# Eight tiles phase by phase, with rows parked in DRAM between phases

**Profiler page.** How to read it: one execution, slowest core, us unless ns; L and a number is a source line. 1 busy time by engine, 2 the same in 40 slices (tenths; PEclk the granted TensorE clock), 3 DMA queues, 4 the chain that set the end, 5 groups by cost and what they waited for, 6 DMA issues and landing times.

```text
span 3480.1 us, 48952 instructions; the slowest of 8 cores (3466.3 to 3480.1 us)
## 1 busy us (share of the span) xinstructions
PE 3028.9 (87%) x16050; PEld 1387.3 (40%) x16050; DVE 1404.6 (40%) x2881; ACT 979.2 (28%) x1951; POOL 613.4 (18%) x493
## 2 busy tenths in 40 slices
PE   3589955598999999797999999798999999798996
PEld 1233422244444444343444444343444444343443
DVE  1123445366223223756323223757323223756321
ACT  1102122143212222434312222433322222443211
POOL 1110111022010012233110012243111012233111
PEclk9789976899999999999999999999999999999998
DMA  9989999966455645656564645656465645556452
GB/s 186 171 176 205 191 170 167 154 162 151 148 175 163 207 150 164 144 156 149 156 206 159 208 149 164 146 155 162 146 210 168 208 145 167 143 163 154 150 183 103
DMA packets 507221, 577.07 MB, mean 166 GB/s; under 512 B 310960, under 2 KB 396576, under 8 KB 506976
## 3 DMA queue, kind: packets, MB, share of 16 engines
q1 hardware_dynamic: 398512, 490.44, 50.4%
q0 software_dynamic: 108464, 83.50, 16.2%
HBM read 523.59 MB, written 69.13 MB: 170 GB/s over the span
## 4 chain that ended last, share of the span: by engine, by line
PE 66%; DMA 10%; DVE 9%; issue 5%; SPq 4%; ACT 3%; POOL 1%; DVEq 0%; ACTq 0%; POOLq 0%
PE ps L482 41%; PE ps L539 17%; PE ps L640 3%; PE ps L781 3%; DVE smax L1113 2%; DVE ps L1111 2%; DMA PT<-Pb 2%; SPq L1471 2%; SPq L1479 1%; DMA xbuf<-xp 1%; DMA ring<-wsc 1%; DMA ring<-f1u 1%; ACT Pb L820 1%; DMA yp<-xbuf 1%; ACT Pb L879 1%
## 5 line engine op out<-in xcount | busy, mean ns | idle before, releaser
L482 PE MATMUL ps<-hT,ring 128*128 128x512 bf16 x7744 | 1769.4, 387 | 119.3 <-DVE hT L1008 51.9
L482 PEld LDWEIGHTS ps<-hT,ring 128*128 128x128 bf16 x7744 | 747.7, 99 | 1046.5 <-issue 219.3
L539 PE MATMUL ps<-ring,bufABC 128*128 128x512 bf16 x2816 | 616.9, 380 | 4.3 <-DMA ring<-wsc 4.3
L1088 DVE TENSOR_TENSOR bufABC<-ps,sgt 128x512 bf16<-128x512 f32 x352 | 240.6, 690 | 822.8 <-PE ps L482 777.7
L857 ACT ACTIVATE sgt<-ps 128x512 f32<-128x512 f32 x352 | 209.2, 595 | 991.6 <-PE ps L482 887.4
L539 PEld LDWEIGHTS ps<-ring,bufABC 128*128 128x128 bf16 x2816 | 274.1, 98 | 343.1 <-issue 18.1
L841 ACT ACTIVATE Pb<-ps 128x512 bf16<-128x512 f32 (+1 forms) x198 | 118.1, 597 | 745.7 <-PE ps L539 571.6
L1312 POOL TENSOR_SCALAR bufE<-bufE,rpost 128x1024 f32<-128x1024 f32 x28 | 48.6, 1736 | 1446.0 <-DVE rpost L1033 1446.0
L879 ACT ACTIVATE Pb<-ps,negm 128x256 bf16<-128x256 f32 (+2 forms) x544 | 207.7, 466 | 200.8 <-DVE negm L1116 107.0
L1111 DVE TENSOR_TENSOR ps<-ps,biasT 128x1024 f32<-128x1024 f32 (+2 forms) x136 | 160.8, 1182 | 84.9 <-PE ps L596 84.6
L1023 DVE TENSOR_TENSOR bufD<-ps,gb 128x512 f32<-128x512 f32 x64 | 44.2, 692 | 353.5 <-ACT Pb L841 352.0
(11 more groups left out here) (177 smaller groups left out, 1982.6 us busy)
## 6 DMA issues: line engine op xcount, KB each, us to landing
ring<-wsc SPq DMA_DIRECT2D x759, 512.0 KB, 4.1
wsc<-ring SPq DMA_DIRECT2D x33, 512.0 KB, 8.5
yp<-xbuf POOLq DMA_DIRECT2D x32, 512.0 KB, 7.4
xbuf<-xp POOLq DMA_DIRECT2D x7, 2048.0 KB, 14.6
wsc<-win POOLq DMA_DIRECT2D x17, 512.0 KB, 52.7
ring<-f1g POOLq DMA_DIRECT2D x11, 512.0 KB, 20.0
ring<-f1u POOLq DMA_DIRECT2D x11, 512.0 KB, 22.3
wsc<-f2g POOLq DMA_DIRECT2D x11, 512.0 KB, 42.4
```

The costliest lines, as they stand in the source:

```text
L482: ins = e.matmul(out=bank(k, b), lhsT=ring[:, slot, kc * 256 + lc * 128:kc * 256 + (lc + 1) * 128], rhs=rhs[:, kc, :], start=(kc == 0), st ...
L539: ins = e.matmul(out=bank(k, b)[0:rows(u), :], lhsT=lhsT, rhs=ring[:, sd, at + i * 512:at + (i + 1) * 512], start=(fc == 0), stop=(fc == 21))
L1088: e.tensor_tensor(out=act[:, fc, :], in0=bank(k, (fc % 2) * 2 + 1), in1=sgt[:, fc % 2, :], op=ALU.mult).then_inc(S["act"], up("act", k, fc))
```

**Starting point.**

| | before |
|---|---|
| lowest, median and highest of three runs | 3483.18, 3738.87, 3761.75 us |
| profiled execution | 3481.69 us |
| span of its slowest core | 3480.1 us |
| TensorE matmul busy | 3028.9 us (87%) |
| VectorE, ScalarE, GpSimd busy | 1404.6, 979.2, 613.4 us |
| moved by DMA | 577.07 MB, mean 166 GB/s |
| mean granted clock, core 0 to core 7 | 0.945 to 0.948 |

**Reference program.**

```python
def layer_forward(x, mixer, ...):
    x = x + 0.5 * rms_norm(swiglu(rms_norm(x, norm_g[0]), f1_g, f1_u, f1_d), norm_g[1])
    h = rms_norm(x, norm_g[2])
    q, k, v, u, gv, ga, gb = jnp.split(h @ w_in, SPLIT_POINTS, axis=-1)
    u = jax.nn.gelu(u, approximate=False)
    vn = layer_norm(jax.nn.gelu(gv, approximate=False), ln_g, ln_b)
    attn, gm, state = mixer(q, k, v, u, vn)
    merged = jax.nn.sigmoid(ga) * (attn @ w_ba) + jax.nn.sigmoid(gb) * (gm @ w_bg)
    x = x + rms_norm(merged @ w_o, norm_g[3])
    x = x + 0.5 * rms_norm(swiglu(rms_norm(x, norm_g[4]), f2_g, f2_u, f2_d), norm_g[5])
    return x, state
```

**Modification.** The order of the stages becomes F1 of tiles 0 to 7, M of tiles 0 to 7, and F2 of tiles 6, 7, 0 to 5. Where a half of `xbuf` passes to another tile after F1 or M, SyncE's queue stores the four blocks of rows to `xsc` in DRAM, waits for the stores, and loads the next tile's rows; this stands among the ring loads of the stage that follows. After F2 GpSimd's queue still stores the output and loads the next tile, now from `xsc`. A feed-forward whose next stage has such fresh rows squares them at step 9 of 11 and scales them at step 10, not at steps 6 and 8.

The 33 conversions of F2's weights are spread in GpSimd's program over stages 3 to 7. The set-up that TensorE did in one block in the first stage is cut into three steps there, and the eight bias products move to the second stage, two banks in turn.

```diff
+TILES = [(0, 1, 2, 3, 4, 5, 6, 7)]
 def schedule():
     out = []
-    for n in range(0, NPT, 2):
-        for ph in ("F1", "M", "F2"):
-            out += [Stage(ph, n), Stage(ph, n + 1)]
+    for grp in TILES:
+        out += [Stage("F1", t) for t in grp] + [Stage("M", t) for t in grp]
+        out += [Stage("F2", t) for t in grp[-2:] + grp[:-2]]
     return out
...
+CONV_AT = [3] * 9 + [4] * 6 + [5] * 6 + [6] * 6 + [7] * 6
...
# TensorE: the feed-forward
-                    if k == 0 and j == 8:
-                        init()
+                    if k == 0 and 7 <= j < 10:
+                        init(j - 7)
                     for lc in range(2):
+                        if k == 1 and j >= 7:
+                            bias_init(2 * (j - 7) + lc)
...
+            def bias_init(n):
+                w.wait_ge("bias%d" % (n // 4))
+                if n < 2:
+                    begin(1, 7 - n)
+                else:
+                    w.wait_ge("ld", "bias", n - 2)
+                e.matmul(out=bank(1, 7 - n % 2), lhsT=jsb, rhs=(stmp if n // 4 else ustg)[:, n % 4, :], start=True,
+                         stop=True).then_inc(S["lp"], up("lp", "bias", n))
...
# ScalarE: the feed-forward (VectorE has the same 6 -> 9 for the root)
-                    if more and j == 6:
+                    if more and j == (9 if swapped(k + 1) else 6):
                         prenorm_sq(k + 1)
-                    if more and j == 8:
+                    if more and j == (10 if swapped(k + 1) else 8):
                         prenorm_scale(k + 1)
...
# GpSimd
-            for i in range(PER, NPIECE):
-                for d_ap, s_ap in conv_aps(i, wsc[i]):
...
+            for i in range(PER, 2 * PER):
+                convs = convert(i)
             for k, st in enumerate(SCHED):
+                for i in range(2 * PER, NPIECE):
+                    if CONV_AT[i - 2 * PER] == k:
+                        convs = convert(i)
                 if st.ph == "M" and use_pool(k):
                     mixer(k)
                 post_norm(k)
...
# SyncE
+            def swap(k):
+                n = follower(k)
+                if n is None or SCHED[k].ph == "F2":
+                    return
+                t, tn = SCHED[k].t, SCHED[n].t
+                for u in range(4):
+                    w.wait_ge("xu" if on_pool(k, u) else "xd", k, u)
+                    r0 = t * TT + u * 128
+                    e.dma_start(out=xsc[r0:r0 + 128, :], in_=xbuf[:, t % 2, u, :]).then_inc(
+                        S["xw"], up("xw", *((k,) if u == 3 else ()), by=16))
+                w.wait_ge("xw", k)
+                rows_in = xp if fresh(n) else xsc
+                e.dma_start(out=xbuf[:, tn % 2, :, :],
+                            in_=rows_in[tn * TT:(tn + 1) * TT, :].rearrange("(tt p) d -> p tt d", p=128)).then_inc(
+                    S["xm%d" % (tn % 2)], up("xm%d" % (tn % 2), n, by=16))
...
# SyncE, mixer stage
                     ring_load(k, i)
                     i += 1
+                    if i == 12:
+                        swap(k - 1)
...
# SyncE, feed-forward stage
-                    if k == 0 and i == 16:
-                        late_loads()
+                    if k == 0 and i == 22:
+                        table_out()
+                    if i == 11 and k:
+                        swap(k - 1)
+                    if k == 1 and i == 12:
+                        bias_loads()
```

More of the change, by code:

```diff
@@ L30 @@
         "q qcopy qcS sga sgb gelu ugelu down dpiece bn vn score neg expo es esx pv norm carry ga tga gb tgb sgS "
-        "gat gadd gm gatS gmS bg ba t1 t2 mg mS init lp ld dinit tsc bias0 bias1 kvo gvo yo").split()
+        "gat gadd gm gatS gmS bg ba t1 t2 mg mS mgS vnS xw init lp ld dinit tsc bias0 bias1 kvo gvo yo").split()
 SEMS += ["ring%d" % s for s in range(NSLOT)] + ["conv%d" % s for s in range(NCONV)]
-SEMS += ["tr%d" % s for s in range(5)] + ["pt%d" % s for s in range(NPB)] + ["at0", "at1", "xl0", "xl1", "lnS", "xs"]
+SEMS += ["tr%d" % s for s in range(5)] + ["pt%d" % s for s in range(NPB)] + ["at0", "at1", "xl0", "xl1", "xm0", "xm1", "lnS", "xs"]
 SEMS += ["xi%d" % s for s in range(4)] + ["wb%d" % s for s in range(NSLOT)] + ["rc%d" % s for s in range(NSLOT)]
@@ L116, in __init__, with holder, follower, fresh @@
         self.n = 5 if self.samp else 4
+TILES = [(0, 1, 2, 3, 4, 5, 6, 7)]
 def schedule():
     out = []
-    for n in range(0, NPT, 2):
-        for ph in ("F1", "M", "F2"):
-            out += [Stage(ph, n), Stage(ph, n + 1)]
+    for grp in TILES:
+        out += [Stage("F1", t) for t in grp] + [Stage("M", t) for t in grp]
+        out += [Stage("F2", t) for t in grp[-2:] + grp[:-2]]
     return out
 SCHED = schedule()
+def holder(k):
+    done = [i for i in range(k) if SCHED[i].t % 2 == SCHED[k].t % 2]
+    return done[-1] if done else None
+def follower(k):
+    after = [i for i in range(k + 1, len(SCHED)) if SCHED[i].t % 2 == SCHED[k].t % 2]
+    return after[0] if after and SCHED[after[0]].t != SCHED[k].t else None
+def fresh(k):
+    return all(s.t != SCHED[k].t for s in SCHED[:k])
 BATCHES = [(0, 8), (8, 16), (16, 22)]
@@ L200, in build_program @@
     wsc = nc.dram_tensor("wsc", [NPIECE, 128, 2048], BF16, kind="Internal").ap()
+    xsc = nc.dram_tensor("xsc", [SEQ, D], F32, kind="Internal").ap()
     tsc = nc.dram_tensor("tsc", [16, 384], F32, kind="Internal").ap()
@@ L249, in build_program @@
         mT = bufD.rearrange("p a b -> p (a b)").rearrange("p (c t) -> p c t", c=8)
-        postE = ustg = bufE[:].rearrange("p a b -> p (a b)").bitcast(F32)
+        postE = bufE[:].rearrange("p a b -> p (a b)").bitcast(F32)
         postD = scr = bufD[:].rearrange("p a b -> p (a b)").bitcast(F32)
+        ustg = postE.rearrange("p (c n) -> p c n", c=4)
         oh_sb = scr[0:32, 0:384]
@@ L265, in build_program @@
         onesb = gvbuf[:, 0, 768:832].bitcast(BF16)
+        jsb = gvbuf[:, 1, 0:128]
         Pb = sb("Pb", [128, NPB, 4, 256], BF16)
@@ L348, in earlier, with swapped @@
             return done[-1] if done else None
+        def swapped(k):
+            p = holder(k)
+            return p is not None and SCHED[p].t != SCHED[k].t
         def carry_of(k):
@@ L446, in hT_ready @@
                     w.wait_ge("hT", k, u)
[L448 to L477, removed]
@@ new lines, in init @@
+            def init(step):
+                if step == 0:
+                    w.wait_ge("dinit")
+                    w.wait_ge("init", "ones")
+                    e.matmul(out=bank(0, 6)[0:16, 0:384], lhsT=tbl_sb[:], rhs=oh_sb[:], start=True,
+                             stop=True).then_inc(S["lp"], up("lp", "tbl"))
+                    w.wait_ge("ld", "wsmask")
+                    for g in range(4):
+                        ins = e.transpose(out=bank(0, 7)[:, g * 128:(g + 1) * 128], in_=ws_sb[:, g, :], identity=identf)
+                    ins.then_inc(S["lp"], up("lp", "ws"))
+                elif step == 1:
+                    w.wait_ge("ld", "tst")
+                    for s in range(2):
+                        ins = e.transpose(out=bank(0, 6)[:, s * 128:(s + 1) * 128], in_=ck_sb[:, s, :], identity=identf)
+                    ins.then_inc(S["lp"], up("lp", "ck"))
+                    w.wait_ge("ld", "wsT")
+                    e.matmul(out=bank(0, 7), lhsT=onesb, rhs=wsT[:].rearrange("p g i -> p (g i)"), start=True,
+                             stop=True).then_inc(S["lp"], up("lp", "rs"))
+                else:
+                    w.wait_ge("ld", "ck")
+                    e.matmul(out=bank(0, 6)[:, 0:128], lhsT=onesb[0:32, :], rhs=wsTs[:].rearrange("p g i -> p (g i)"), start=True,
+                             stop=True).then_inc(S["lp"], up("lp", "rsS"))
@@ L557, in down_bank @@
                         w.wait_ge("actS", k, 1)
+                    elif k == 1 and u >= 2:
+                        w.wait_ge("ld", "bias", 7 - (u - 2))
                     else:
@@ L698, in mixer @@
                     if kind == "GTS":
-                        w.wait_ge("vn", k, "S")
+                        w.wait_ge("vnS", k)
                         w.wait_ge("sgS", k)
@@ L762, in mixer @@
                                 if st.samp:
-                                    w.wait_ge("mg", k, "S")
+                                    w.wait_ge("mgS", k)
                             else:
@@ L800, in x_ready @@
             def x_ready(k, u):
-                p = earlier(k, u)
-                if p is not None:
+                p = earlier(k, u) if u == "S" else holder(k)
+                if p is None:
+                    if u == "S":
+                        w.wait_ge("xs")
+                    elif k == 0:
+                        w.wait_ge("xi%d" % u, 0)
+                    else:
+                        w.wait_ge("xl1", 1)
+                elif u == "S" or SCHED[p].t == SCHED[k].t:
                     w.wait_ge("xu" if on_pool(p, u) else "xd", p, u)
[L805 to L808, removed]
                 else:
```

(99 more changed lines are left out.)

4 lines of the change are left out of this document (2 added, 2 removed).

**Estimate beforehand.** The prediction took the kernel to be bound by transfers where the change acts. It summed 3483 - 105 - 15 - 20 + 55 to about 3398 us, said 3395 us, and gave 3320 to 3465 us as the range.

**Outcome.** The edit cost 2.4% of the run time.

The changed kernel is slower: the ratio to the kernel before is 1.0243, with a 95% interval of 1.018 to 1.0307. It took 3564.36 and 3574.29 us, beside 3483.18 and 3485.95 us before. Two more times of each kernel, 3738.87 to 3914.84 us, are left out of the comparison, for the reason given with the times before.

What follows compares the result with a forecast made beforehand.

Steps and rivals of the forecast that it cites:

- The mixer no longer waits for its conversions: First mixer: seven more first feed-forward stages ahead let weight conversion finish, returning nearly all of about 105 us lost.
- The bias leaves the first stage: First stage: the bias's DRAM trip, stopping TensorE 22 us and more, moves under second-stage work; 15 us counted.
- the first stage is short of weights anyway: First stage: reason for counting only 15 us of the bias's stop of 22 us and more.
- Reads at step 9 hide the reload between pairs: Feed-forward: reading next rows at step 9 of 11, not 6, hides write and reload; some 20 us over three pairs.
- Fourteen swaps at 4 us: Weight-loading queue: 14 swaps of 2 MB out and in each leave about 4 us uncovered, adding 55 us.
- a ring of 21.6 us: Weight ring: six pieces of 16 matmuls cover about 21.6 us of a swap's some 26 us hold-up.
- where the engines have room: DMA engines: moved bytes rise by a tenth, which was taken to fit in their spare room.
- the conversion had time to finish: Before the first mixer: seven more first feed-forward stages give conversion time to finish; nearly all of 105 us back.
- The strongest way to slower: Weight queue: store waits leave the ring dry, 14 swaps add 364 us, about 3707 us; slower overall had chance 0.09.

**Why the prediction was wrong.**

The changed kernel took 2.4% more time (3564 us against 3483 us), where 3395 us and a range of 3320 to 3465 us had been forecast. **The main cause:** in each of the seven F1 stages behind the first, the swap of rows holds up the weight loads behind it in SyncE's queue, and in six of the seven the float32-to-bf16 conversions on GpSimd's queue run beside it, which makes TensorE stand for some 25 us and not 5 us. With the conversions of four of those stages started only after the swap's load had landed, their waits for weights fell from 102.1 to 24.5 us and the kernel to 3500.55 us, the time of the kernel before on that chip (3499.88 us). With the swaps on ScalarE's queue instead, and the conversions left as they were, it took 0.9893 of the kernel before. With no conversion at all, no swap stopped TensorE for more than 4.92 us.

Point by point, with each term as it was predicted and as it was measured on core 4. Gains of 107.0 and 36.6 us, a loss of 227.2 us in the seven F1 stages behind the first, and 0.9 us less everywhere else make up the 82.7 us by which the span grew. Stages are counted from 0, so these seven are stages 1 to 7. Conversions ran beside all of them but stage 3.

- *The mixer no longer waits for its conversions: 105 us back.* Right: M of tile 0 went from 309.3 to 202.3 us, 107.0 us.
- *The bias leaves the first stage: 15 us.* Right in kind, too small: stage 1 starts 36.6 us sooner. Some 14 us of it came back there: the eight products take 8.2 us, and with their loads on another queue the stage was 5.8 us shorter. The argument that the first stage is short of weights anyway holds in part; it still waits for float32 weights, 21.2 us in seven stops for one of the matrices.
- *Reads at step 9 hide the reload between pairs: 20 us.* Too large. In the kernel before, the two stages in which such reloads ran, at the end of each of the first three pairs and behind it, took 118.5 and 119.6 us, 121.2 and 116.9 us, and 116.4 and 116.2 us, where a feed-forward stage without any stop takes 116.2 us. So at most some 12 us could be had, and all stretches other than the three named sum to -0.9 us.
- *Fourteen swaps at 4 us, 55 us in all.* **This is the step that failed.** The mechanism was named: the next piece stands behind store and load, for 26 us against a ring of 21.6 us. The hold-up was mis-sized. In six F1 stages it was 41 to 44 us, from the first store to the restart of TensorE, and their stops are 154 us (24.91, 27.14, 24.91, 24.31, 26.22 and 26.66), where 24 us had been counted for six. The durations put in, 7.4 us for a store and 14.6 us for a load, were medians over the whole run, and the sentence "where the engines have room" came from the steady stretch; in stage 4, beside six conversions, the stores took 16.8 us and the load 18.1 us. Where no conversion ran, 4 us was near: stage 3 stopped for 4.77 us, the kernel with no conversion at all for 1.4 to 4.9 us a swap, and the mixer stages not once. That is luck in part, since both terms were some 5 us too large: in stage 3 the hold-up was 21.6 us, and TensorE had 16.8 us of work left when the first store was issued.
- *What else stages 1 and 2 lost.* They run under the mixer's conversions, with DMA shares of 1.19 and 1.11, and stop at three more places: 12.79 us behind the bias loads and 14.35 and 13.82 us in the down products. In the down products the next weights stand behind four transposes of the next stage's input, which go through SyncE's queue too. To issue them took 20.86 and 20.09 us there, and 7.36 us in stage 3. That the conversion had time to finish was true for the mixer, and left out who pays meanwhile. With no conversion, stage 2 took 125.5 us and not 166.1 us.
- *The clock.* It was not in the sum. From 712 to 1290 us the mean granted clock is 0.91, and 0.99 over the same stages with the swaps on ScalarE's queue; the 160 matmuls behind a stop of 24 to 27 us took 36.2 to 37.0 us, 34.69 us behind a stop of 1.36 us, but also 37.43 us behind one of 3.43 us. That is some 2 us a stage, small beside the stop itself.

The strongest way to slower had been put at 3707 us, by fourteen swaps at their full 26 us, if the wait for the store left the ring dry. Six of the fourteen cost 24 to 27 us, but that the price fits is chance: it is a hold-up of 41 to 44 us with 16.8 us of it covered, and not one of 26 us with nothing covered.

How the stop is made up: in every kernel with the swap in SyncE's queue, each F1 stage that stopped there did so 16.8 us after the first store, and stood until the first weights issued behind the swap had landed. In stage 6, SyncE stood 22.3 us from the first store to the load, and the weights behind it took 20.02 us. With the swap cut to 16 of its 1024 columns, these were 15.8 and 16.95 us, and the four stops 58.9 us in place of 102.1 us; in stage 3 of that kernel, where no conversion ran, they were 3.8 and 3.9 us, with no stop. So more than half of the four stops is latency beside the conversions, in the stores that SyncE stands still for and in the first weights after them, and the rest is bytes. The Trainium skill, in "DMA: Bandwidth & Descriptors", section "Queues, rings and completion order", says that on each DMA engine the descriptors of one queue are consumed in ring order and that the engine goes round between the queues that have work. The traces agree. Behind the swap's load of 2 MB the weights took 11.39 us in stage 3, and behind one of 32 KB the 3.9 us above; beside conversions the order counted for less, 20.02 against 16.95 us. And with the swap on ScalarE's queue, a ring load still took 14.2 us at the median while swap and conversions ran. What that other queue removed is the pause in which SyncE issued no weights.

What stays open: how the stops of 24.91 and 12.79 us in stage 1 divide between the swap, the bias loads and the mixer's conversions. With the bias loads on another queue, the two, 37.7 us together, became one of 31.3 us, and the stage went from 182.9 to 177.1 us. Delaying the mixer's conversions was not tried. The swaps on ScalarE's queue also stood at other steps, so queue and place are not told apart there.

**What to carry to other kernels.**

Price a transfer by the stretch in which it will run, not by its median over the run: here the same store took 5.5 us in one stage and 16.8 us in the next. Look at what else is released early in that stretch: conversions that began a few us ahead of the swap met it in four stages running, and one wait that put them behind it was worth 78 us of waiting. A transfer that its issuer must wait for is a risk in the queue that feeds the busiest engine, as everything behind it inherits its latency. Compare that hold-up with the work that is left when it begins (16.8 us here), and not with the whole buffer (21.6 us).

**What the runs showed of the hardware.**

- A small transfer is not a quick one when the DMA engines hold long work: four stores of 8 KB kept SyncE from its next issue for 15.8 us beside six conversions, and for 3.8 us in a stage without them. Four of 512 KB took 8.7 us from the first issue to the next load in the kernel with no conversion (899.04 to 907.75 us on its core 1).
- The issuing queue mattered at equal bytes: the ratio to the kernel before was 1.0243 with the swaps in SyncE's queue and 0.9893 with those of the F1 stages in ScalarE's. The Trainium skill, in "DMA: Bandwidth & Descriptors", section "Issuing engines are not separate DMA queues", says that starting DMAs from several engines only saves the issuing time. For the transfers themselves the runs agree, since the swap got no faster (17.8 us a store). But they show more: the other queue also spared the weights the 20.23 us for which SyncE had stood still until the stores had landed.
- A DMA share of 0.68 to 0.74 over a stage hid a ring that ran dry in it for 25 us: the share is a mean, and the stop of stage 4 (750.5 to 775.4 us) lay in the 54 us where the engines were at 90% or more.
